# Input RMSNorm inside the first mixer phase, and the sample tile taken first

**Profiler page.** The page is one execution under the profiler, slowest core; times in us unless marked ns, Lnnn a source line. Parts: engine busy times, 40 slices in busy tenths (PEclk is TensorE's granted clock), DMA queues, the critical chain, the costliest instruction groups (busy, mean ns, idle before and its releaser), DMA issues.

```text
span 3317.8 us, 38513 instructions; the slowest of 8 cores (3269.0 to 3317.8 us)
## 1 busy us (share of the span) xinstructions
PE 1609.1 (49%) x12026; PEld 1032.2 (31%) x12126; DVE 1483.9 (45%) x3483; ACT 928.0 (28%) x1867; POOL 41.2 (1%) x75
## 2 busy tenths in 40 slices
PE   1166663266663224344314313434423316999995
PEld 0044442144442113334312213423322213444442
DVE  3333334233343145565614226566624344544557
ACT  1134332134432034433412024343322122111111
POOL 0000000000000100000000100000000000000000
PEclk9987776577775556666655556766655557988997
DMA  3210002500002400000001400000001320211202
GB/s 113 38 33 1 1 1 58 117 1 1 1 11 73 67 1 1 1 1 1 1 5 47 102 1 1 1 1 1 1 4 26 92 45 1 43 34 26 38 21 102
DMA packets 103241, 92.23 MB, mean 28 GB/s; under 512 B 23104, under 2 KB 91072, under 8 KB 100480
## 3 DMA queue, kind: packets, MB, share of 16 engines
q0 software_dynamic: 7488, 34.67, 6.2%
q1 hardware_dynamic: 95552, 55.10, 5.9%
HBM read 97.36 MB, written 27.05 MB: 38 GB/s over the span
## 4 chain that ended last, share of the span: by engine, by line
PE 40%; DVE 21%; DMA 16%; issue 12%; ACT 10%; DVEq 1%; SPq 0%; ACTq 0%; another core or an unknown queue 0%; POOL 0%; POOLq 0%
PE psum L177 37%; ACT arena L185 10%; DVE arena L199 9%; DVE arena L189 6%; DMA cvp<-arena 4%; DMA arena<-conv_w 4%; DVE arena L194 2%; PE psum L181 2%; DMA arena<-w_h 2%; DVE arena L195 2%; DVE arena L323 1%; DMA arena<-st_h 1%; DMA arena<-st_s 1%; DMA sss<-arena 1%; DMA hgs<-arena 1%
## 5 line engine op out<-in xcount | busy, mean ns | idle before, releaser
L177 PE MATMUL psum<-arena 128*128 128x128 bf16 (+4 forms) x11288 | 1516.0, 297 | 1384.5 <-DVE arena L189 735.9
L177 PEld LDWEIGHTS psum<-arena 128*128 128x128 bf16 (+1 forms) x11388 | 959.0, 119 | 1949.0 <-issue 1703.9
L185 ACT ACTIVATE arena<-arena 128x512 f32<-128x512 f32 (+7 forms) x1056 | 568.5, 581 | 1009.1 <-DVE arena L189 286.4
L185 ACT ACTIVATE arena<-psum 128x512 f32<-128x512 f32 (+4 forms) x742 | 344.0, 495 | 1335.9 <-PE psum L177 972.5
L189 DVE TENSOR_TENSOR arena<-psum,arena 128x512 f32<-128x512 f32 (+6 forms) x648 | 447.0, 722 | 487.9 <-PE psum L177 252.5
L189 DVE TENSOR_TENSOR arena<-arena 128x512 f32<-128x512 f32 (+4 forms) x306 | 198.3, 661 | 388.1 <-ACT arena L185 367.9
L199 DVE SCALAR_TENSOR_TENSOR arena<-arena 128x128 f32<-128x128 f32 (+2 forms) x1037 | 319.5, 362 | 80.5 <-ACT arena L185 65.4
L181 PE MATMUL psum<-arena 128*128 128x128 bf16 (+3 forms) x738 | 110.2, 313 | 309.9 <-ACT arena L185 230.9
L199 DVE SCALAR_TENSOR_TENSOR arena<-arena,psum 128x128 f32<-128x128 f32 x384 | 133.1, 347 | 216.8 <-PE psum L177 168.3
L181 PEld LDWEIGHTS psum<-arena 128*128 128x128 bf16 (+3 forms) x738 | 83.6, 151 | 321.8 <-issue 321.4
L199 DVE SCALAR_TENSOR_TENSOR arena<-psum,arena 128x512 bf16<-128x512 f32 (+1 forms) x160 | 97.8, 611 | 153.3 <-ACT arena L185 129.1
(11 more groups left out here) (20 smaller groups left out, 44.1 us busy)
## 6 DMA issues: line engine op xcount, KB each, us to landing
arena<-xp SPq DMA_DIRECT2D x16, 512.0 KB, 14.1
arena<-w_h POOLq DMA_DIRECT2D x16, 512.0 KB, 18.0
arena<-st_h SPq DMA_DIRECT2D x32, 256.0 KB, 2.9
hgs<-arena SPq DMA_DIRECT2D x32, 256.0 KB, 2.3
arena<-st_s SPq DMA_DIRECT2D x32, 256.0 KB, 2.9
sss<-arena SPq DMA_DIRECT2D x32, 256.0 KB, 2.3
arena<-w_u POOLq DMA_DIRECT2D x8, 1024.0 KB, 8.2
arena<-w_d POOLq DMA_DIRECT2D x8, 1024.0 KB, 8.4
```

Of the source, the lines that this page charges most:

```text
L177: return lambda pe: pe.matmul(out, lhsT, rhs, start=start, stop=stop)
L185: return lambda a: a.activation(out=out, in_=in_, func=func, **kw)
```

**Starting point.**

| what | us |
|---|---|
| measured, median of 2 (3284.26 to 3287.41) | 3285.84 |
| the profiled execution, its own time | 3319.3 |
| its span (slowest core) | 3317.8 |
| norms of the 17 tiles, up to the first barrier | 0 to 144 |
| first H phase, eight pairs of prompt tiles | 144 to 523 |
| first H phase, sample by itself | 523 to 625 |
| second H phase | 625 to 1104 |
| first M phase (small loads until 1187) | 1104 to 1883 |

**Computes.**

```python
h = rmsnorm(x, ln1)
q, f_raw, i_in, g, z, xbc, dt_raw = split(h @ w_in)
# HGRN2, 8 heads: per-channel decay f, S = f*S + k v^T, o = S^T q
f = lb + (1 - lb) * sigmoid(f_raw); k = 1 - f
o_hg, hg_s = hgrn2_recurrence(q, k, i_in, log(f), hg_s0)
o_hg = rmsnorm(o_hg, hg_norm) * silu(g)
# Mamba-2, 16 heads in 2 groups: causal conv of 4 taps, then SSD
xs, bm, cm = split(silu(conv(conv0, xbc)))
y, ssm_s = ssd_scan(xs, softplus(dt_raw + dt_bias), -exp(a_log), bm, cm, ssm_s0)
y = rmsnorm_by_group((y + d_skip * xs) * silu(z))
x = x + concat(o_hg, y) @ w_out
x = x + relu(rmsnorm(x, ln2) @ w_up)**2 @ w_down
# outputs: rmsnorm(x, ln_f), the states, the last 3 rows of the conv
```

**Modification.** The separate norm of the tiles goes. In the first H phase each `front` begins with it, in one step that emits all of its instructions, with the sum of squares on ACT instead of DVE and `er` and `eo` as scratch. `ORDER` puts the sample tile first, in all four phases. The buffer parity `p` is now handed out as chains end (`PAR`), and the recurrent state has its own parity `q`; `back` uses `q` for `St` and `STt` alone. The second state buffers get a memset. The rest of the diff is a check and a print while the program is built.

```diff
@@ run_chains
         active = []
+        free = list(range(K))
         nxt = 0
         while active or nxt < NT:
             while len(active) < K and nxt < NT:
-                active.append(chain(nxt))
+                T_ = ORDER[nxt]
+                PAR[T_] = free.pop(0)
+                active.append((chain(T_), T_))
                 nxt += 1
-            for g_ in list(active):
+            for it_ in list(active):
                 try:
-                    next(g_)
+                    next(it_[0])
                 except StopIteration:
-                    active.remove(g_)
+                    active.remove(it_)
+                    free.append(PAR[it_[1]])
+
+    ORDER = [NTP] + list(range(NTP))
+    PAR = {}
...
+    def rms_to_hT(xt, xtag, xn, xnres, hTv, hres, gcol, gres, junk, jres, on_act=False):
+        if on_act:
+            S.op('act', actf(junk, xt, AF.Square, accum_out=rstd_s[:, 0:1]), r=[xtag], w=[jres, 'ssq'])
+        else:
+            S.op('dve', (lambda v, xt=xt, junk=junk: v.scalar_tensor_tensor(
...
-    xnN = [ar.bf(1024), ar.bf(1024)]; junkN = ar.f32(1024)
-    for T in range(NT):
+    for T in ORDER:
         S.dma('sp', x1t(T), xsrc(T), w=['x1_%d' % T])
-    for T in range(NT):
-        rms_to_hT(x1t(T), 'x1_%d' % T, xnN[T % 2], 'xnN%d' % (T % 2), hTv_all[:, :, T * 128:(T + 1) * 128],
-                  'hT_%d' % T, g1col, 'g1col', junkN, 'junkN')
...
         def front(T):
-            p = T % 2
+            p = PAR[T]
+            q = T % 2
             hv = hTv_all[:, :, T * 128:(T + 1) * 128]
             hres = 'hT_%d' % T
+            if hb == 0:
+                rms_to_hT(x1t(T), 'x1_%d' % T, er[p].bitcast(BF), 'er%d' % p, hv, hres, g1col, 'g1col',
+                          eo[p].bitcast(BF), 'eo%d' % p, on_act=True)
+                yield None
```

More of the change, by code:

```diff
@@ L76, in op @@
             self.cnt[eng] = n
-        self.prog[eng].append(('op', fn, inc))
+        import sys as _s
+        self.prog[eng].append(('op', fn, inc, _s._getframe(1).f_lineno, (tuple(r), tuple(w))))
         self._record(('e', eng, n), r, w)
@@ L134, in check @@
                         pc[e] += 1; progress = True
-        stuck = {e: (pc[e], len(self.prog[e]), self.prog[e][pc[e]][:3] if pc[e] < len(self.prog[e]) else None) for e in ENG}
+        stuck = {e: (pc[e], len(self.prog[e]), self.prog[e][pc[e]][:3] if pc[e] < len(self.prog[e]) else None,
+                     [it[3:] for it in self.prog[e][pc[e]:pc[e] + 3] if it[0] == 'op']) for e in ENG}
         ok = all(pc[e] == len(self.prog[e]) for e in ENG)
-        print('DEADLOCK CHECK', 'ok' if ok else 'STUCK', stuck if not ok else '', {k: v for k, v in val.items() if k[0] == 'e'})
+        if not ok:
+            print('DEADLOCK CHECK STUCK', stuck)
         return ok
@@ L141, in emit @@
         nc = self.nc
+        if not self.check():
+            raise RuntimeError('semaphore schedule would deadlock')
         with nc.Block() as block:
@@ L313, in run_chains @@
             while len(active) < K and nxt < NT:
-                active.append(chain(nxt))
+                T_ = ORDER[nxt]
+                PAR[T_] = free.pop(0)
+                active.append((chain(T_), T_))
                 nxt += 1
-            for g_ in list(active):
+            for it_ in list(active):
                 try:
-                    next(g_)
+                    next(it_[0])
                 except StopIteration:
-                    active.remove(g_)
[L322 to L325, removed]
+                    active.remove(it_)
[7 more added lines that the diff above has]
+            S.op('dve', (lambda v, xt=xt, junk=junk: v.scalar_tensor_tensor(
+                out=junk, in0=xt, scalar=1.0, in1=xt, op0=ALU.mult, op1=ALU.mult, accum_out=rstd_s[:, 0:1])),
+                r=[xtag], w=[jres, 'ssq'])
         S.op('act', actf(rstd_s[:, 1:2], rstd_s[:, 0:1], AF.Ln, scale=1.0 / D, bias=epsc[:, 0:1]),
@@ L377, in phase_H @@
         S.op('pool', lambda g: g.memset(St[0], 0.0), w=['St0'])
+        S.op('pool', lambda g: g.memset(St[1], 0.0), w=['St1'])
         S.op('pool', lambda g: g.memset(Sbf[0], 0.0), w=['Sbf0'])
@@ L444, in back @@
                 for h in range(4):
-                    yield S.op('dve', stt(St[1 - p][:, hsl[h]], St[p][:, hsl[h]], Epos[p][:, h * 128 + 127:h * 128 + 128],
-                                          bM[:, hsl[h]], ALU.mult, ALU.add), r=['St%d' % p, R('Epos'), nM], w=['St%d' % (1 - p)])
+                    yield S.op('dve', stt(St[1 - q][:, hsl[h]], St[q][:, hsl[h]], Epos[p][:, h * 128 + 127:h * 128 + 128],
+                                          bM[:, hsl[h]], ALU.mult, ALU.add), r=['St%d' % q, R('Epos'), nM], w=['St%d' % (1 - q)])
                 release(nM)
-                yield S.op('act', actf(Sbf[(T + 1) % 3], St[1 - p], AF.Copy), r=['St%d' % (1 - p)], w=['Sbf%d' % ((T + 1) % 3)])
+                yield S.op('act', actf(Sbf[(T + 1) % 3], St[1 - q], AF.Copy), r=['St%d' % (1 - q)], w=['Sbf%d' % ((T + 1) % 3)])
                 if T == NTP - 1:
-                    yield S.dma('sp', hgp[hb * 4:(hb + 1) * 4].rearrange('h k v -> k h v'), v3(St[1 - p], 4), r=['St%d' % (1 - p)],
+                    yield S.dma('sp', hgp[hb * 4:(hb + 1) * 4].rearrange('h k v -> k h v'), v3(St[1 - q], 4), r=['St%d' % (1 - q)],
                                 w=['hgp_out'])
@@ L593, in phase_M @@
         S.op('pool', lambda g_: g_.memset(STt[0], 0.0), w=['STt0'])
+        S.op('pool', lambda g_: g_.memset(STt[1], 0.0), w=['STt1'])
         S.op('pool', lambda g_: g_.memset(STb[0], 0.0), w=['STb0'])
@@ L749, in back @@
                 yield S.op('pe', mm(bM, Btok[p], xdtte[p]), r=[R('Btok'), R('xdtte')], w=[nM])
-                STo = STt[p].rearrange('p (h c) -> p h c', h=8)
-                STn = STt[1 - p]
+                STo = STt[q].rearrange('p (h c) -> p h c', h=8)
+                STn = STt[1 - q]
                 yield S.op('dve', tt(STn.rearrange('p (h c) -> p h c', h=8), STo, cd.unsqueeze(2).to_broadcast([128, 8, 64]), ALU.mult),
-                           r=['STt%d' % p, R('sm_cd')], w=['STt%d' % (1 - p)])
-                yield S.op('dve', tt(STn, STn, bM, ALU.add), r=['STt%d' % (1 - p), nM], w=['STt%d' % (1 - p)])
+                           r=['STt%d' % q, R('sm_cd')], w=['STt%d' % (1 - q)])
+                yield S.op('dve', tt(STn, STn, bM, ALU.add), r=['STt%d' % (1 - q), nM], w=['STt%d' % (1 - q)])
                 release(nM)
-                yield S.op('act', actf(STb[(T + 1) % 3], STn, AF.Copy), r=['STt%d' % (1 - p)], w=['STb%d' % ((T + 1) % 3)])
+                yield S.op('act', actf(STb[(T + 1) % 3], STn, AF.Copy), r=['STt%d' % (1 - q)], w=['STb%d' % ((T + 1) % 3)])
                 if T == NTP - 1:
@@ L759, in back @@
                     for j in range(4):
-                        yield S.op('pe', tr(bW[:, jsl[j]], STn[:, jsl[j]], identf), r=['STt%d' % (1 - p), 'cst'], w=[nW], inc=(j == 3))
+                        yield S.op('pe', tr(bW[:, jsl[j]], STn[:, jsl[j]], identf), r=['STt%d' % (1 - q), 'cst'], w=[nW], inc=(j == 3))
                     yield S.op('act', actf(Lh[p][:, 0:512], bW, AF.Copy), r=[nW], w=[R('Lh')])
```

**After the run.** Change in run time: +9.1%.

The changed kernel takes 3605.4 us against 3292.3 us for the kernel before, run beside it: a ratio of 1.0909 (95% interval 1.088 to 1.0938), 9% slower. Some executions of a kernel run a few per cent longer, at a lower granted clock on half of the cores, so each ratio compares the other executions alone (here 3591.6 against 3292.1 us on average), while a time given beside it is the median of all. The profiled execution of the changed kernel has a span of 3578.4 us, against 3317.8 before. The kernel before was profiled in an execution 27 us above its median, and 29 us of that show in the MLP, whose program did not change (671 us there, 642 after); these 29 us say nothing of the change.

A forecast was written before the change was run, and what follows sets the result against it. It took each stretch to last as long as its chain of hand-overs, not its busiest engine. 3286 - 94 (start) + 75 (norm) + 14 (H) + 48 (M) gave about 3329 us, stated as 3315; range 3200 to 3420.

The forecast's parts named there:

- two long chains no longer cover one another: H and M phases after the sample: pairs run projections beside recurrence, 47 us a pair in H and 70 in M.
- the price of a pair out of step: H and M phases: an out-of-step pair takes an estimated 47 us in H, and 70 in M against 65 before.
- strongest way to slower: Tile pairs after the sample: being out of step costs 15% rather than 6%, giving 3430 us.
- the fused norm: First H phase: projections wait for each tile's norm; two tiles hide under the weights, fifteen pay 5 us each, plus 75 us.
- the sum, 3329: Whole kernel: 3286 - 94 + 75 + 14 + 48 us, lowered to 3315 because the sample may overlap better than credited.
- The hidden sample: H phases: 2.6 prompt tiles run beside the sample, nearly cancelling the slower pairs, plus 7 us per H phase.
- The start: Before the first H phase: without the separate norm the first weight load goes at about 50 us, not 144, minus 94 us.
- The small stores at the end of M: Last prompt tile's stores stand before the barrier, 55 us exposed; plus 24 us per M phase, all told.

**Why the prediction was wrong.**

The prediction was 3315 us, within 2% of before, with a range up to 3420; the changed kernel takes 3605.4 us against 3292.3. The main cause is the order of the tiles: taking the sample first leaves the two interleaved chains out of step for the rest of every phase. It was named in the prediction, with its direction, and priced far too low.

- **The cause, stated outright.** The sample tile makes 393 program steps in phase H where a prompt tile makes 149 (one more each where the norm is inside): two tiles and 95 steps. So when it ends, its neighbour has just finished its projections (91 or 92 steps), and each later tile meets the other's recurrence with its own projections. In M it is 547 steps against 214, two tiles and 119, where the projections with the conv take 129. Starting the second chain that much later in the kernel before, and changing nothing else, gave a ratio of 1.1119. Letting two tiles start together again in the changed kernel gave 1.0039 in place of 1.0909.

- **Why out of step is slower.** That "two long chains no longer cover one another" was the prediction's own mechanism, and the chain that ended last bears it out. In step, two tiles do the same thing side by side, and the hand-overs of one are covered by the other's work. Out of step, the recurrence of one tile is a chain of single short instructions from engine to engine, and the projections of the other follow it through the same queues one instruction at a time, for that is how the program interleaves them. On the chain that ended last, a pair in H has 13.5 us of ACT and 12.5 us of DVE, where in step it has 4.3 and 7.2; TensorE has less than before, 18.7 us against 26.3 (the prediction's 23.6 was its longest stretch alone). The Trainium skill's page "PSUM — Partial Sum Buffer", section "Engine vs sequencer instructions", says that the queues of ScalarE and VectorE are strict first-in first-out and that matmuls start and complete in program order. No run here tests that by itself; in keeping with it, changing nothing but the order in which the program is emitted gave the ratio of 1.1119.

- **The mis-sized term.** The step that failed is the price of a pair out of step. The prediction took 47 us for an out-of-step pair in H (44.2 before) and 70 in M (65 before). They took 52.8 and 78.5. After the sample some 13.4 tiles are left, 6.7 pairs: 5.8 us more for each is 39 us in every H phase, 8.5 us more is 57 in every M phase, 192 us in all, of the 290 by which the time was missed. It had allowed 15% for its strongest way to slower; the pairs grew by about 20% and 21%. Of the rest, 43 us are the fused norm (below) and 14 the step from the sum, 3329, down to the 3315 that was said; what is left, some 40 us, is not broken down here.

- **The hidden sample** was not the error. The prediction credited it in H with about 12 us a phase: 19 for the slower pairs, less the 7 that it added. With two tiles always starting together the second H phase took 465.9 us against 480.8 before, so sample first was worth 15 us there. Out of step it took 518.6, 38 more, where the slower pairs alone come to 58: about 20 hidden.

- **The start** was right in direction and near in size: minus 94 us predicted, minus 104 measured (first weights at 40.5 us instead of 144.3).

- **The fused norm** was put at plus 75 us. With the tiles in step that is what it costs, 77 us (first H phase 560.2 us, second 483.2, with the norm fused and the sample last). That kernel is 0.8% faster than before (ratio 0.9921). Out of step, the case that the prediction was about, it costs 118 us (636.9 against 518.6), which eats the whole gain at the start: with the sample first and the norm separate the ratio is 1.0887, with it fused 1.0909. In step, the norms of two tiles share one pause of the projections; out of step each tile makes a pause of its own, in the middle of the other's recurrence. In the timeline of the changed kernel's first H phase TensorE stands 4.01 us for the norm of one tile, then 2.75 us more:

```profile
418.38 1.01 PE L186 MATMUL psum<-arena 128*128 128x128 bf16 x8 [4.01 <-ACT arena L190]
419.18 0.74 PE L182 MATMUL psum<-arena 128*128 128x128 f32 x2
...
419.50 3.03 DVE L199 TENSOR_SCALAR arena<-psum,arena 128x128 bf16<-128x128 bf16 x8 [3.35 <-PE psum L186]
...
422.67 6.51 PE L182 MATMUL psum<-arena 128*128 128x512 bf16 x25 [2.75 <-DVE arena L199]
```

- **The small stores at the end of M** were thought to come out from under the sample and to stand before the barrier, 55 us exposed. They were on the chain that ended last before the change as well, and not at the barrier: the store of the state (`ssp`) queues behind them, and DVE waits for it inside the last tile, to write the same buffer again. The kernel before has that wait as well. By the costliest groups of both pages (count, busy us, mean ns, idle before and its releasers), before, after, and in the changed kernel with the tiles put back in step:

```profile
L195 DVE TENSOR_SCALAR arena<-psum,arena 128x128 f32<-128x128 f32 x272 | 73.2, 343 | 114.3 <-DMA ssp<-arena 103.9
```

```profile
L200 DVE TENSOR_SCALAR arena<-psum,arena 128x128 f32<-128x128 f32 x272 | 78.3, 344 | 210.6 <-DMA ssp<-arena 133.8
```

```profile
L200 DVE TENSOR_SCALAR arena<-psum,arena 128x128 f32<-128x128 f32 x272 | 75.1, 343 | 187.0 <-DMA ssp<-arena 160.5
```

  That is 52 us a phase before, 67 after and 80 in step: 15 and 28 us more, where the sum had them as part of plus 24. So with the sample first the stores do cost something: put back in step, the M phases stay 33 and 42 us longer than before, and up to 28 of that can be this wait.

What stays open is how much of an out-of-step pair's extra time is the bare length of one tile's chain and how much is one tile's instructions standing in the other's way in the queues. No run separated the two. TensorE's granted clock is not the cause in H: at 0.77 in both, the kernel before takes 44.2 us a pair and the same kernel with the chains apart 51.0; the changed kernel's own stretch has 0.71, and up to 1.8 of its 8.6 us more can go with that. In M the clock fell too, from 0.66 to 0.63 with the chains apart, so there its part is not shown; but TensorE's time on the chain fell from 21.1 to 19.4 us a pair, and ACT's and DVE's rose by 14.2 together.

**What to carry to other kernels.**

Where a program interleaves two chains step by step, the distance between them is a design value: count the steps of each kind of tile, see where an odd one leaves its neighbour, and start the next two together if it leaves them apart. Here that one condition moved the ratio from 1.0909 to 1.0039. A stage that is moved into a pipeline is worth what it frees at its old place less the wait that it adds at the new one (104 us less 77, or less 118), and that wait depends on whether two tiles pay it together.

**What the runs showed that was not expected.**

- Overlapping the stretch that is heavy for TensorE with the stretch of many small ACT and DVE instructions took longer than doing like stretches side by side: 51.0 us a pair in H instead of 44.2, and 78.4 in M instead of 64.8. The Trainium skill's page "Perfetto Trace Analysis", section "Optimization Strategy", says that interleaving regimes with different busiest engines may improve performance; with the interleaving fixed one instruction to one in the program, these runs show the reverse.
- A tile running by itself at the end of a phase can cost little: with the sample first and the pairs in step, tile 15 alone still left the second H phase 15 us shorter than before. That holds for H: in M, where the last tile also has the small stores, the phases were 33 and 42 us longer.
